# RWKV chunk inverse: 32x32 diagonal blocks in five levels and a second substitution step, in place of a 64x64 inverse in six levels

## The edit

The 64x64 inverse of a chunk is replaced by the inverses of its two 32x32 diagonal blocks. The levels become five for a prompt chunk, and each matmul of a level works on a 32x32 block, four blocks (two heads, two halves of a chunk) in turn. The identity is no longer added from a constant in the first level; a matmul against `ident` brings the matrix into PSUM in the form that DVE adds it to. The update rows are then found in two steps: `seq_u` applies the diagonal inverses, `cross` multiplies the off-diagonal block with the second block's inverse (copied by `x_copy`), and `seq_u_low` adds to the lower update rows what the upper ones contribute, so that the copy of the update becomes two. The scores and the tokens of the next chunk move to other places between the levels, and `state` comes after the fourth level and no longer after the third.

```diff
...
         yr = at(W1 + 2304, 4, T)
         X0 = W1 + 4608
         prep = at(W1 + 2304, 5, 2, T)
-        XPA = at(X0, 2, 2, 2, 3, 64)
-        PF = at(X0 + 1536, 2, 4, 64)
+        XPA = at(X0, 2, 2, 2, 3, 32)
+        PF = at(X0 + 1536, 2, 4, 32)
+        Yc = at(X0 + 1792, 4, 32)
         tok = at(X0 + 2048, 2, 4, 3, 64)
         R1 = sqf[:, 0:256].rearrange("p (a b) -> p a b", a=4)
         U = sqf[:, 256:512].rearrange("p (a b) -> p a b", a=4)
...
         ORDER = (0, NCR, *range(1, NCR))
         AT_S = ORDER.index(NCR)
         AT_K = 7
-        TOP = [5 if c < NCR else 2 for c in ORDER]
+        TOP = [4 if c < NCR else 2 for c in ORDER]
         LB = [sum(t + 1 for t in TOP[:i]) for i in range(NCR + 2)]
         R1N = [i + 1 + (i >= AT_S) for i in range(NCR + 1)]
         NST = [sum(c < NCR for c in ORDER[:i]) for i in range(NCR + 2)]
+        UCN = [i + 2 * NST[i] for i in range(NCR + 2)]
 
 
         actv = at(0, FT, T)
...
                 def rows2():
                     return [(slice(64 * h, 64 * h + 64)) for h in range(2)]
 
+                def blocks():
+
+                    return [(slice(32 * b, 32 * b + 32), 32 * (b % 2)) for b in range(4)]
+
                 def scores(i, ps):
                     c = ORDER[i]
                     cols = slice(LR * c, LR * c + LR)
...
                             last = mm(b[r, 256:320], AR[r, p, 0, cols], BK[r, p, 0, cols])
                         last.then_inc(S("rk_sc"), 1)
 
-                def tokens(i):
+                def tokens(i, qs=(0, 1)):
                     c = ORDER[i]
                     cols = slice(LR * c, LR * c + LR)
-                    for q in range(2):
+                    for q in qs:
                         if 2 * i + q >= 1:
                             pe.wait_ge(S("rk_tokc"), 2 * i + q)
                         for p in (2 * q, 2 * q + 1):
...
                             pe.wait_ge(S(f"rk_lc{q}"), LB[i] + k)
                         for pp in range(2):
                             p = 2 * q + pp
-                            b = PP[1][:, q, 192 * pp:192 * pp + 192]
-                            for r in rows2():
-                                if k == 0:
-                                    mm(b[r, 0:64], Gs[r, g, p, 256:320], Gs[r, g, p, 0:64])
-                                    last = mm(b[r, 128:192], Gs[r, g, p, 0:64], Gs[r, g, p, 256:320])
-                                    continue
+                            b = PP[1][:, q, 96 * pp:96 * pp + 96]
+                            if k == 0:
+                                for r, e in blocks():
+                                    mm(b[r, 0:32], Gs[r, g, p, 256 + e:288 + e], Gs[r, g, p, e:e + 32])
+                                for r, e in blocks():
+                                    mm(b[r, 32:64], Gs[r, g, p, 256 + e:288 + e], ident[r, r])
+                                for r, e in blocks():
+                                    last = mm(b[r, 64:96], Gs[r, g, p, e:e + 32], Gs[r, g, p, 256 + e:288 + e])
+                                continue
+                            for r, _ in blocks():
                                 v = XPA[r, q, k % 2, pp, :, :]
                                 if k < top - 1:
-                                    mm(b[r, 0:128], v[:, 2, :], v[:, 0:2, :])
+                                    mm(b[r, 0:64], v[:, 2, :], v[:, 0:2, :])
                                 else:
-                                    last = mm(b[r, 64:128], v[:, 2, :], v[:, 1, :])
-                                if k < top:
-                                    last = mm(b[r, 128:192], v[:, 0, :], v[:, 2, :])
+                                    last = mm(b[r, 32:64], v[:, 2, :], v[:, 1, :])
+                            if k < top:
+                                for r, _ in blocks():
+                                    v = XPA[r, q, k % 2, pp, :, :]
+                                    last = mm(b[r, 64:96], v[:, 0, :], v[:, 2, :])
                         last.then_inc(S(f"rk_lv{q}"), 1)
 
                 def seq_r1(i):
...
                     pe.wait_ge(S("rk_tokc"), 2 * i + 2)
                     pe.wait_ge(S("rk_st"), NST[i] + 1)
                     if i:
-                        pe.wait_ge(S("rk_uc"), i)
+                        pe.wait_ge(S("rk_uc"), UCN[i])
                     if c == NCR:
                         pe.wait_ge(S("rS_in"), 16)
                         for p in range(RP):
...
                     for q in range(2):
                         pe.wait_ge(S(f"rk_lc{q}"), LB[i + 1])
                     for p in range(RP):
-                        for r in rows2():
-                            last = mm(bank(5)[r, 256 + 64 * p:320 + 64 * p], PF[r, i % 2, p, :], R1[r, p, :])
+                        for r, e in blocks():
+                            last = mm(bank(5)[r, 256 + 64 * p:320 + 64 * p], PF[r, i % 2, p, :], R1[r, p, :], p == 0,
+                                      p == RP - 1 and (e == 0 or ORDER[i] == NCR))
+                    last.then_inc(S("rk_u"), 1)
+
+                def cross(i):
+
+                    for q in range(2):
+                        pe.wait_ge(S(f"rk_lc{q}"), LB[i + 1])
+                    if i:
+                        pe.wait_ge(S("rk_yc"), i)
+                    for p in range(RP):
+                        for h in range(2):
+                            up, low = slice(64 * h, 64 * h + 32), slice(64 * h + 32, 64 * h + 64)
+                            last = mm(bank(6)[up, 256 + 32 * p:288 + 32 * p], Gs[low, i % 2, p, 256:288],
+                                      PF[low, i % 2, p, :])
+                    last.then_inc(S("rk_u"), 1)
+
+                def seq_u_low(i):
+
+                    pe.wait_ge(S("rk_uc"), UCN[i] + 2)
+                    for p in range(RP):
+                        for h in range(2):
+                            up, low = slice(64 * h, 64 * h + 32), slice(64 * h + 32, 64 * h + 64)
+                            last = mm(bank(5)[low, 256 + 64 * p:320 + 64 * p], Yc[up, p, :], U[up, p, :], False,
+                                      p == RP - 1)
                     last.then_inc(S("rk_u"), 1)
 
                 def seq_ys(i):
                     c, g = ORDER[i], i % 2
-                    pe.wait_ge(S("rk_uc"), i + 1)
+                    pe.wait_ge(S("rk_uc"), UCN[i + 1])
                     if i:
                         pe.wait_ge(S("rk_yc"), i)
                     for p in range(RP):
...
                 pe.wait_ge(S("rw_gatec"), 4)
                 tokens(0)
                 for i in range(NCR + 1):
-                    after = i < NCR
+                    after, sampled = i < NCR, i == AT_S + 1
+                    crossed = i and ORDER[i - 1] < NCR
                     level(i, 0)
                     if i:
                         seq_r1(i - 1)
                     if AT_K <= i < AT_K + 2:
                         s5_kernel(i - AT_K)
+                    if crossed:
+                        cross(i - 1)
                     if not after:
                         s5_transpose(2)
                     level(i, 1)
                     if i:
                         seq_u(i - 1)
-                    if not after:
+                    if after:
+                        tokens(i + 1, (0,))
+                    else:
                         s5_transpose(3)
                     level(i, 2)
+                    if crossed:
+                        seq_u_low(i - 1)
+                    if TOP[i] == 4:
+                        if after and not sampled:
+                            scores(i + 1, (0,))
+                        level(i, 3)
+                        if not after:
+                            s5_transpose(4)
                     if i:
                         seq_ys(i - 1)
-                    if TOP[i] == 5:
-                        for k in (3, 4, 5):
-                            level(i, k)
-                            if not after:
-                                s5_transpose(k + 1)
-                            if i == AT_S + 1:
-                                if k < 5:
-                                    sample_states(k - 3)
-                            elif after and k < 5:
-                                scores(i + 1, (2 * k - 6, 2 * k - 5))
+                    if TOP[i] == 4:
+                        if sampled:
+                            sample_states(0)
+                        elif after:
+                            scores(i + 1, (1,))
+                        level(i, 4)
+                        if sampled:
+                            sample_states(1)
+                        elif after:
+                            scores(i + 1, (2, 3))
+                        else:
+                            s5_transpose(5)
                     if after:
-                        if TOP[i] != 5 or i == AT_S + 1:
+                        if TOP[i] != 4 or sampled:
                             scores(i + 1, range(RP))
-                        tokens(i + 1)
```

(73 more changed lines are left out.)

## What the kernel has to compute

```python
def rwkv7_recurrence(r, w, k, v, kk, a, S0):
    def step(S, xs):
        rt, wt, kt, vt, kkt, at = xs
        sa = jnp.einsum('bhvk,bhk->bhv', S, -kkt)
        S = S * wt[:, :, None, :] + sa[..., None] * (kkt * at)[:, :, None, :] + vt[..., None] * kt[:, :, None, :]
        return S, jnp.einsum('bhvk,bhk->bhv', S, rt)
...
even_mixer(...):
    yr, S = rwkv7_recurrence(r4, decay.reshape(shp), k4, v4, kk, a.reshape(shp), S0.astype(f32))
    yr = head_layer_norm(yr, ln_r_g, ln_r_b, RWKV_LN_EPS)
    yr = yr + jnp.sum(r4 * k4 * r_k.astype(f32).reshape(RWKV_HEADS, RWKV_HD), -1, keepdims=True) * v4
```

## The kernel as it stood

| | |
|---|---|
| median of three runs | 1764.38 us |
| profiled execution, its span | 1761.8 us |
| PE busy (matmul) | 1633.3 us, 93% |
| PEld busy (weight load) | 1576.4 us, 89% |
| DVE busy | 1043.1 us, 59% |
| ACT busy | 477.3 us, 27% |
| POOL busy | 877.9 us, 50% |
| chain that ended last, PE's share | 34% |

### One profiled run, no edit

How to read it: one execution, slowest core, us unless ns; L and a number is a source line. 1 busy time by engine, 2 the same in 40 slices (tenths; PEclk the granted TensorE clock), 3 DMA queues, 4 the chain that set the end, 5 groups by cost and what they waited for, 6 DMA issues and landing times. The chain is left out here.

```text
span 1761.8 us, 35355 instructions
## 1 busy us (share of the span) xinstructions
PE 1633.3 (93%) x14910; PEld 1576.4 (89%) x14910; DVE 1043.1 (59%) x1533; ACT 477.3 (27%) x691; POOL 877.9 (50%) x731
## 2 busy tenths in 40 slices
PE   6999997588996999999989998999999999998996
PEld 5999995487886999999989998977799999998996
DVE  4813886656556777776632239676676777664012
ACT  4102324510133343333310031131414333332001
POOL 4645567279105644444366756700374444445763
PEclk8989997698998999999989999998999999999998
DMA  4211220210116222222223221274322222222222
GB/s 176 84 48 60 73 89 28 73 50 3 57 36 246 88 84 83 84 84 83 72 66 86 77 80 60 71 210 132 104 96 74 82 83 84 84 83 63 79 83 89
DMA packets 50685, 149.19 MB, mean 85 GB/s; under 512 B 17552, under 2 KB 19232, under 8 KB 48416
## 3 DMA queue, kind: packets, MB, share of 16 engines
q1 hardware_dynamic: 50592, 147.91, 26.6%
HBM read 127.58 MB, written 19.13 MB: 83 GB/s over the span
## 5 line engine op out<-in xcount | busy, mean ns | idle before, releaser
L280 PE MATMUL PP<-arena_r,dual_r 128*128 128x288 f32 (+1 forms) x6428 | 1122.2, 299 | 47.3 <-POOL dual_r L267 16.4
L280 PEld LDWEIGHTS PP<-arena_r,dual_r 128*128 128x128 f32 (+1 forms) x6428 | 968.2, 190 | 52.0 <-issue 25.1
L280 PE MATMUL PP<-hT_r,dual_r 128*128 128x288 f32 (+1 forms) x2176 | 649.0, 298 | 0.0
L267 POOL TENSOR_TENSOR dual_r<-w_ring,dual_r 128x1024 fp32r<-128x1024 f32 (+1 forms) x198 | 484.7, 2448 | 17.6 <-ACT dual_r L1992 4.6
L267 POOL TENSOR_TENSOR dual_r<-w_ring,cst 128x1024 fp32r<-128x1024 f32 (+1 forms) x114 | 217.9, 1911 | 415.5 <-PE PP L280 263.2
L280 PEld LDWEIGHTS PP<-hT_r,dual_r 128*128 128x128 f32 (+1 forms) x2176 | 412.3, 189 | 1.4
L270 DVE SCALAR_TENSOR_TENSOR rowbuf<-rowbuf,convp 128x592 f32<-128x592 f32 x176 | 271.3, 1541 | 91.2 <-ACT rowbuf L2015 90.6
L280 PE MATMUL PP<-arena 64*64 64x64 f32 (+9 forms) x3608 | 200.8, 254 | 32.5 <-DVE arena L267 14.5
L280 PEld LDWEIGHTS PP<-arena 64*64 64x64 f32 (+3 forms) x3608 | 177.9, 147 | 52.4 <-issue 29.3
L1992 ACT ACTIVATE dual_r<-w_ring 128x1024 fp32r<-128x1024 f32 x84 | 89.2, 1062 | 332.1 <-PE PP L280 332.1
L267 DVE TENSOR_TENSOR xT<-PP,xT 128x576 f32<-128x576 f32 x32 | 24.2, 758 | 259.5 <-PE PP L280 259.5
(11 more groups left out here) (282 smaller groups left out, 1361.8 us busy)
## 6 DMA issues: line engine op xcount, KB each, us to landing
w_ring<-in_w SPq DMA_DIRECT2D x150, 512.0 KB, 3.5
w_ring<-in_w_down SPq DMA_DIRECT2D x32, 448.0 KB, 3.3
w_ring<-in_w_down SPq DMA_DIRECT2D x16, 512.0 KB, 3.6
xT<-in_x SPq DMA_DIRECT2D x8, 576.0 KB, 7.1
gy_scratch<-dual SPq DMA_DIRECT2D x1, 2304.0 KB, 8.7
dual<-gy_scratch SPq DMA_DIRECT2D x1, 2304.0 KB, 13.8
out_y<-hT SPq DMA_DIRECT2D x4, 576.0 KB
xT<-in_C SPq DMA_DIRECT2D x1, 2064.0 KB, 8.6
```

Of the source, the lines that this page charges most:

```text
L267: return eng.tensor_tensor(out, a, b, op)
L280: return nc.tensor.matmul(out, lhsT, rhs, start=start, stop=stop)
```

## Forecast, written ahead of the run

PE was taken as the bound: levels and update 5.6 us instead of 7.0, with copies, exposed waits and shorter DVE steps 1.7 us off each of eight chunks, 14 us, giving 1750 us, range 1734 to 1790.

## Measured

Run time went up by 1.4%.

The changed kernel takes 1787.41 us, the median of four runs (1784.71 to 1795.13), against 1764.05 us for the kernel before (1763.18 to 1765.29): 1.0141 times as long, with a 95% interval of 1.012 to 1.0161. The prediction was 1750 us, so it went the wrong way; the time lies inside the range of 1734 to 1790 us, close to its upper end.

A forecast was written before the change was run, and what follows sets the result against it.

The forecast's parts named there:

- The bound: RWKV stage: PE bounds a steady chunk, busy 14.36 of 15.00 us; its order and DVE's waits follow it.
- The step that failed: Levels and update: 14.5 ns per 32x32 record with four row groups, so 5.6 us a chunk instead of 7.0.
- the sum: Per chunk: cheaper levels and update, two more ACT copies, newly exposed waits, shorter DVE steps; 1.7 us off each of eight.
- The way to the other side: RWKV chunks: 29.9 ns floor per record; 192 more cost 5.7 us, 1.3 back; 35 us added, 1799 us; slower 0.36.
- the cheap reading: PE records: 58 ns limit per row group, so four groups in turn give 14.5 ns a record; faster 0.56.
- The longer update path: Update path: two more copies on ACT, counted without a size of their own within the 1.7 us off a chunk.

## Looking back

### Why the prediction was wrong

The change makes the kernel slower, 1787.41 us against 1764.05, because it gives PE more instructions than reach it in the time. PE's instructions arrive in blocks of 256, which are 128 records (a record is one matmul entry of the profile with its weight load; a float32 matmul has two). Where PE had run dry, it went on 1.3 to 1.6 us after a block of 16 KB had landed, and one block later 3.55 to 4.17 us after that, so a record costs 27.7 to 32.6 ns there, whatever it does in the array. A chunk of the kernel before has 400 records, which at 27.9 ns need 11.2 us, and took 15.0 us. A chunk of the changed kernel has 592, which need 16.5 us, and takes 17.1 to 17.4 us where nothing else disturbs it. In the stage PE stood still for want of instructions for 19.9 us in twenty stops, each about a multiple of 127 or 128 records from the one before, where the kernel before had one such stop of 2.4 us. These 17.5 us more stand against a stage that grew by 18.7 us.

- **The bound was right for the kernel before, and was taken over unasked.** The prediction said that PE bounds a chunk, with 14.36 of 15.00 us busy. That holds. But it weighed the records after by what the array needs for them, and in the changed kernel PE is idle for 3.19 of 17.35 us of a chunk. With every 32-column matmul of the levels streaming twice its columns the kernel took 1788.66 us, and a chunk at full clock 17.0 us, no longer than without.
- **The step that failed is the price of a record.** The prediction took 14.5 ns for a 32x32 record with four row groups in turn, so that levels and update would cost 5.6 us a chunk in place of 7.0, and with the rest 1.7 us would come off a chunk. In bursts 14.5 ns is even too much: 69 records took 10.6 ns each. Over a chunk it is half of what a record costs, because each also uses 1/128 of a block of instructions. In place of 1.7 us off a chunk there were about 2.4 us on it (15.00 to 17.35 us): three stops make 2.66 us, and the rest of the chunk became 0.3 us shorter.
- **A second term was missing.** Even without the stops the step would have given little, as PE's busy time in such a chunk fell by 0.2 us (14.36 to 14.16) and not by 1.4. A chunk of the changed kernel changes ten times between 64x64 and 32x32 matmuls, that of the kernel before not once, and each change took 121 to 149 ns from start to start. Less the distance of records of one shape, that is about 1.2 us a chunk by estimate, which the sum put at nothing; no run here changed it alone.
- **The way to the other side had the right direction with another reason.** The prediction also reckoned with 29.9 ns, the mean of the 16-column matmuls of the kernel before, as a floor for every record, and so came to 1799 us. There is no such floor for the single record, as the 10.6 ns show, but the mean price is near it, because of the instruction supply. The prediction gave slower a chance of 0.36 and chose the cheap reading. The averages that it used can't tell the two apart. The trace of the kernel before could have ruled out the floor: the starts of those 16-column records alternate between about 4 and 54 ns. It could hardly have shown the supply, since its 64x64 matmuls ask for a record every 29 ns on average and stopped for instructions only once.
- **The number of records decides, which was shown both ways.** With 64 useless records more in each of nine chunks the kernel took 1805.44 us, 18.0 us more, 31 ns a record, about three times what such a record takes in a burst. With the factors kept in bfloat16, so that 112 matmuls of a chunk became one record in place of two and nothing else of the change was undone, it took 1767.96 us, 19.4 us less. This second run also relieves the array (PE's busy time in the stage fell by 13.2 us); what tells the two apart is that twice the columns cost nothing in a chunk at full clock, and that each stop ends shortly after the landing of a block.
- **The longer update path cost less than it looked, but not nothing.** Without the second substitution step and its copies the changed kernel took 1776.0 us, 11.4 us less. By the price of a block some 7 of these would be its 32 records a chunk; but the stops fell only from 19.9 to 18.1 us, so how the 11.4 us divide isn't shown.
- **The order was not the cause.** The kernel before with the new places of scores, tokens and states took 1759.96 us, some 4 us less than without.

The Trainium skill, Runtime: NRT & Kernel Launch, section "Instruction fetch mechanics", says that the sequencer fetches its instructions by itself in blocks of 16 KiB, 256 instructions, while it runs the current ones, and that the cost of a block's boundary is mostly hidden. The trace agrees on the block (16 KB packets, 127 or 128 records between stops). It does not agree that the cost is hidden here: 19.9 us of stops in this stage.

What stays open is the share of the clock. The stage ran at 0.87 of 2.4 GHz for 0.93 before. The lower clock isn't needed for the loss: the undisturbed chunks of 15.00 and 17.35 us both ran at 1.00, and so did two others, which went from 15.30 to 17.10 and from 15.60 to 18.93 us. Nor does it bring the loss by itself: the run with bfloat16 factors had a stage at 0.86 and took 19.4 us less. But a chunk of as many records at 0.83 took 19.62 us with PE busy for 16.82, where the one at 1.00 had 14.16, so the clock has a part in the 23 us, and no run here measured it alone.

### What to carry to other kernels

When a change cuts matmuls into smaller ones, count the instructions of a stage against its time, not only the columns: here 256 PE instructions came every 3.55 us at best where PE waited for them, so a chunk of 592 records of two instructions took over 16 us, whatever the array could do. In a profile this shows as idle time of PE that waits for nothing, in the middle of a run of matmuls, at multiples of one distance in records; the transfers of the instruction queue confirm it when one lands shortly before each restart. One wide matmul over a block-diagonal matrix, in place of two small ones, kept the instructions down (1768.9 us for 1787.41), though it gained nothing on the kernel before.

### What the runs showed of the hardware

- PE's instructions came in packets of 16 KB. At the twenty stops of the changed kernel PE went on 1.3 to 1.6 us after one had landed, and the next one began 1.0 to 1.8 us after that; each took 0.9 to 1.4 us. So a block came every 3.55 to 4.17 us where PE waited for it.
- A change between 64x64 and 32x32 matmuls costs PE time: in the changed kernel's trace the start of the first record in the other shape lies 121 to 149 ns behind that of the last record in the old shape at full clock, where records of one shape follow each other by about 10 ns (32x32) or 29 ns (64x64) on average. The Trainium skill, TensorEngine Tiling (Array Packing), section "Key Properties", says that a change of the tiling mode drains the engine; the 121 to 149 ns fit this.
- Records on 32x32 tiles with four row groups in turn, of 32 and 64 columns mixed, ran at 10.6 ns each in a burst of 69. Those of 64x64 and 64x16 with two row groups started in pairs, about 4 ns apart, and the next pair 54 ns later.
- A wait on PE for a semaphore that had long been reached was not free: 3264 wait instructions made the kernel 287 us longer, 88 ns each, the lower clock of that run included.
